# Up projections of the feed-forward halves as seven block products in place of eight

### What is the reference?

```python
D_MODEL = 1024
D_FF = ((8 * D_MODEL // 3 + 255) // 256) * 256
def swiglu(h, w1, w3, w2):
    return (jax.nn.silu(h @ w1) * (h @ w3)) @ w2
def half_ffn(x, j, s):
    h = modulate(rmsnorm(x, g[2 * s]), mod[:, 3 * s], mod[:, 3 * s + 1])
    y = swiglu(h, p['ffn_w1'][l, j], p['ffn_w3'][l, j], p['ffn_w2'][l, j])
    return x + 0.5 * mod[:, 3 * s + 2][:, None] * rmsnorm(y, g[2 * s + 1])
```

### Which lines change?

The up unit is treated as a 2 x 2 x 2 block product: w1 and w3 stacked give two row blocks, the 1024 features two inner halves, the 640 tokens two column halves. The eight half-size products are replaced by seven, in Winograd's form of Strassen's algorithm, each of 4 blocks x 3 passes = 12 matrix products of 320 columns. Four of the seven weight operands are sums or differences of weight quarters, made on DVE (128x512 each, four per unit), and four of the seven activation operands are sums or differences made once for each feed-forward half. The results of the seven products are combined with adds on DVE, partly in PSUM and partly out of it. Weights pass through a ring of 8 chunks; ACT writes the upper part of a chunk and POOL the lower. The hidden features are grouped 6, 6, 5 and 5 instead of 11 and 11, and each group has its 8 down units. The modulation blocks of w_mod get a buffer of their own, one to a unit. The Fori loops of these stages are unrolled, and semaphores that were one for each layer are shared by the layers. The token mixing is unchanged, apart from its buffers.

```diff
+GROUPS = (6, 6, 5, 5)
+FIRST_F = (0, 6, 12, 17, FT)
+GMAX = max(GROUPS)
+DCH = 3
+RING, CH = 8, 4 * P
+KH = KT // 2
+WINDOWS, STREAM, E0, DN, CLAIM_D, W_UP, W_DN, N_W = [], [], {}, {}, {}, {}, {}, 0
...
+for _g, _n in enumerate(GROUPS):
+    for _f in range(FIRST_F[_g], FIRST_F[_g] + _n):
+        WINDOWS.append(("up", _g, _f))
+        E0[_f] = len(STREAM)
+        W_UP[_f] = N_W
+        N_W += 1
+        STREAM += [("up", _f, _i) for _i in range(7)]
+    for _m, _p in [(0, 0), (1, 0), (0, 1), (1, 1)] + [(_m, _p) for _m in range(2, KT) for _p in range(2)]:
+        DN[_g, _m, _p] = len(STREAM)
+        STREAM.append(("down", _g, _m, _p))
+    for _m in range(KT):
+        WINDOWS.append(("down", _g, _m))
+        if _m % 2 == 0:
+            W_DN[_g, _m] = N_W
+            N_W += 1
...
+                    def lower(s, j):
+                        e = STREAM[j]
+                        w = entry_words(e)
+                        place, source = entry_ap(l, s, j), entry_source(l, s, j)
...
+                            pool.wait_ge(sig.hi_done, (N_ENT - 7 if s else 0) + j - 6)
+                        nc.gpsimd.tensor_tensor(place[:, 1, 0:w], source, place[:, 0, 0:w].bitcast(FP), ALU.subtract)\
+                            .then_inc(sig.lo_done, 1)
...
+                    def lower_sums(s):
+                        for i in range(4 * KH):
+                            t, k = T_ORDER[i]
+                            pool.wait_ge(sig.t_hi, (4 * KH if s else 0) + i + 1)
+                            nc.gpsimd.tensor_tensor(hc[:, 1, T_BLOCK[t], k, :], tdif[:, t, k, :],
+                                                    hc[:, 0, T_BLOCK[t], k, :].bitcast(FP), ALU.subtract)\
+                                .then_inc(sig.t_lo, 1)
...
+                    PRODUCTS = ((0, 0, True), (4, 2, True), (1, 1, True), (5, 0, False), (6, 3, True),
+                                (2, 2, False), (3, 3, False))
+                    def product(w, i, k, base):
+                        block, bank, opens = PRODUCTS[i]
+                        c = base + bank * BANK
+                        x = [hc[:, v, block, k, :] for v in range(2)]
+                        out = ps[:, c:c + HALF]
+                        mm(out, w[:, 0, k, :], x[0], start=opens and k == 0, stop=False, skip_group_check=True)
+                        mm(out, w[:, 0, k, :], x[1], start=False, stop=False, skip_group_check=True)
+                        return mm(out, w[:, 1, k, :], x[0], start=False, stop=k == KH - 1, skip_group_check=True)
+                    def up_products(s, f, base, i, w):
+                        u = UPB(s) + f + 1
+                        if i == 3:
+                            pe.wait_ge(sig.s1_done, u)
+                        if i == 5:
+                            pe.wait_ge(sig.w5_done, u)
+                        if i == 6:
+                            pe.wait_ge(sig.c22_done, u)
+                        for k in range(KH):
+                            last = product(w, i, k, base)
+                        last.then_inc(sig.ent_done, 1)
+                    def first_up(s, base):
+                        H, T = (2 * KT if s else 0) // 2, 4 * KH if s else 0
...
+                    def modulate_blocks(s):
+                        H, M, T = KT if s else 0, KT * s, 4 * KH if s else 0
+                        sums_of = iter(range(4 * KH))
+                        def upper_sum(count):
+                            for _ in range(count):
+                                i = next(sums_of)
+                                t, k = T_ORDER[i]
+                                act.wait_ge(sig.t_sub, T + i + 1)
+                                fn(hc[:, 0, T_BLOCK[t], k, :], tdif[:, t, k, :], ACT.Copy).then_inc(sig.t_hi, 1)
+                        for k in range(KT):
+                            act.wait_ge(sig.hmul_ready, M + k + 1)
+                            for c, cols in enumerate((slice(0, SEQ), slice(SEQ, NTOK))):
+                                last = fn(yT[:, k, cols], yT[:, k, cols], ACT.Identity,
                                           bias=modS[:, 3 * KT * s + k, c:c + 1])
+                            last.then_inc(sig.h_full, 1)
+                            act.wait_ge(sig.h_full, H + k + 1)
+                            if k < KH:
+                                last = fn(hc[:, 0, 0, k, :], yT[:, k, 0:HALF], ACT.Copy)
+                            else:
+                                last = fn(hc[:, 0, 1:3, k - KH, :], halves(yT[:, k, :]), ACT.Copy)
                             last.then_inc(sig.h_hi, 1)
-                    def ffn(s, j):
-                        def one(n, i2, f, count, per):
-                            act.wait_ge(sig.a_lo, i2 * per + (count + 1))
-                            act.wait_ge(sig.unit_done, i2 * 2 + UD(n))
-                            fn(halves(rstd[:, :]), acc(half(n)), ACT.Silu).then_inc(sig.silu_done, 1)
-                            act.wait_ge(sig.unit_evac, i2 * 2 + EV(n))
-                            fn(f, rstd[:, :], ACT.Copy).then_inc(sig.a_hi, 1)
+                            if 1 <= k <= KH:
+                                upper_sum(1)
+                            if k == KH:
+                                first_copy(s)
+                            elif k > KH:
+                                upper_sum(3)
+                        upper_sum(3)
+                        upper(s, 7)
+                    def first_copy(s):
+                        act.wait_ge(sig.ent_done, ENT(s) + 1)
+                        fn(gbuf[:, 0:HALF], ps[:, 0:HALF], ACT.Copy).then_inc(sig.s1_done, 1)
...
+                        hi = a2[:, 0]
...
+                            e, u = E0[x], UPB(s) + x
+                            if x:
+                                act.wait_ge(sig.a_lo, u)
+                                act.wait_ge(sig.ent_done, ENT(s) + e + 1)
+                                c = half(CLAIM[kind, g, x])
+                                fn(gbuf[:, 0:HALF], ps[:, c:c + HALF], ACT.Copy).then_inc(sig.s1_done, 1)
+                            upper(s, e + RING)
+                            upper(s, e + 1 + RING)
+                            upper(s, e + 2 + RING)
+                            act.wait_ge(sig.g_ready, 2 * u + 1)
+                            fn(gbuf[:, 0:HALF], gbuf[:, 0:HALF], ACT.Silu)
+                            upper(s, e + 3 + RING)
+                            upper(s, e + 4 + RING)
+                            upper(s, e + 5 + RING)
+                            act.wait_ge(sig.g_ready, 2 * u + 2)
+                            fn(gbuf[:, HALF:NTOK], gbuf[:, HALF:NTOK], ACT.Silu).then_inc(sig.silu_done, 1)
+                            upper(s, e + 6 + RING)
+                            act.wait_ge(sig.hid_ready, u + 1)
+                            fn(hi[:, x - FIRST_F[g], :], gbuf[:, :], ACT.Copy).then_inc(sig.a_hi, 1)
...
+                    def block_step(s, k):
                         if k < KT:
-                            for c, cols in parts:
-                                last = V.scalar_tensor_tensor(yT[:, k, cols], xT[:, k, cols], gs_all[:, s, k, c:c + 1],
-                                                              rstd[:, cols], ALU.mult, ALU.mult)
-                            last.then_inc(sig.hmul_ready, 1)
-                        if k:
-                            m = k - 1
-                            dve.wait_ge(sig.h_hi, KT * s + m + 1)
-                            for c, cols in parts:
-                                last = V.scalar_tensor_tensor(h2[:, 1, m, cols], yT[:, m, cols],
-                                                              modS[:, 3 * KT * s + m, c:c + 1],
-                                                              h2[:, 0, m, cols].bitcast(FP), ALU.add, ALU.subtract)
-                            last.then_inc(sig.h_ready, 1)
-                    def norm_in(s):
+                            scaled(s, k)
+                        if k == 0:
+                            return
+                        m, H = k - 1, KT * s
+                        dve.wait_ge(sig.h_hi, H + m + 1)
+                        y = halves(yT[:, m, :])
+                        if m < KH:
+                            V.tensor_tensor(hc[:, 1, 0, m, :], yT[:, m, 0:HALF], hc[:, 0, 0, m, :].bitcast(FP),
+                                            ALU.subtract).then_inc(sig.h_lo, 1)
+                            V.tensor_tensor(tdif[:, 0, m, :], y[:, 1, :], y[:, 0, :], ALU.subtract).then_inc(sig.t_sub, 1)
+                            return
+                        i = m - KH
+                        V.tensor_tensor(hc[:, 1, 1:3, i, :], y, hc[:, 0, 1:3, i, :].bitcast(FP), ALU.subtract)\
+                            .then_inc(sig.h_lo, 1)
+                        V.tensor_tensor(tdif[:, 1, i, :], y[:, 1, :], tdif[:, 0, i, :], ALU.subtract)\
+                            .then_inc(sig.t_sub, 1)
```

(150 more changed lines are left out.)

990 lines of the change are left out of this document (531 added, 459 removed).

### Where does the old version spend its time?

How to read it: one execution, slowest core, us unless ns; L and a number is a source line. 1 busy time by engine, 2 the same in 40 slices (tenths; PEclk the granted TensorE clock), 3 DMA queues, 4 the chain that set the end, 5 groups by cost and what they waited for, 6 DMA issues and landing times.

```text
span 3219.7 us, 50925 instructions
## 1 busy us (share of the span) xinstructions
PE 2961.4 (92%) x21012; PEld 2804.9 (87%) x21012; DVE 953.4 (30%) x1578; ACT 572.8 (18%) x970; POOL 1365.4 (42%) x1556
## 2 busy tenths in 40 slices
PE   6999999798888899999989999997988887999996
PEld 3999999698888799999979999996988886999996
DVE  3111111535455531011141101116246466210112
ACT  2000001312213421000130000013122145100011
POOL 1445445343222335544544454453332223555553
PEclk8999999899889899999989999998998998999998
DMA  7332332221112111233213323322111021112211
GB/s 265 131 126 89 131 128 87 93 68 34 43 40 92 53 53 64 79 131 130 90 74 130 124 92 131 126 81 88 56 44 45 28 105 40 66 62 88 78 58 60
DMA packets 46369, 281.85 MB, mean 88 GB/s; under 512 B 5088, under 2 KB 10720, under 8 KB 20512
## 3 DMA queue, kind: packets, MB, share of 16 engines
q1 hardware_dynamic: 39024, 259.43, 22.5%
q10 hardware_dynamic: 7216, 20.60, 1.7%
HBM read 270.04 MB, written 9.97 MB: 87 GB/s over the span
## 4 chain that ended last, share of the span: by engine, by line
PE 85%; DVE 7%; ACT 3%; issue 2%; DMA 1%; DVEq 0%; POOL 0%; ACTq 0%; SPq 0%
PE ps L527 26%; PE ps L529 25%; PE ps L528 25%; ACT rstd L970 2%; PE ps L753 1%; DVE rstd L1399 1%; PE ps L716 1%; PE ps L696 1%; ACT arena L970 1%; PE ps L559 1%; PE ps L736 1%; DVE arena L1387 1%; DMA first_raw<-in_w_mod 1%; PE ps L548 1%; PE ps L760 1%
## 5 line engine op out<-in xcount | busy, mean ns | idle before, releaser
L477 POOL TENSOR_SCALAR wsplit<-raw 128x512 fp32r<-128x512 f32 (+2 forms) x776 | 451.4, 608 | 1814.2 <-issue 788.6
L527 PE MATMUL ps<-h,wsplit 128*128 128x320 f32 (+1 forms) x3488 | 1105.8, 317 | 71.3 <-DVE rstd L1399 32.4
L529 PE MATMUL ps<-h,wsplit 128*128 128x320 f32 (+1 forms) x3488 | 1086.4, 311 | 0.0
L528 PE MATMUL ps<-h,wsplit 128*128 128x320 f32 (+1 forms) x3488 | 1086.3, 311 | 0.0
L482 POOL TENSOR_TENSOR wsplit<-raw,wsplit 128x512 fp32r<-128x512 f32 (+2 forms) x776 | 920.5, 1217 | 0.0
L527 PEld LDWEIGHTS ps<-h,wsplit 128*128 128x128 f32 (+1 forms) x3488 | 662.7, 190 | 111.0 <-DVE rstd L1399 57.6
L528 PEld LDWEIGHTS ps<-h,wsplit 128*128 128x128 f32 (+1 forms) x3488 | 662.8, 190 | 0.0
L529 PEld LDWEIGHTS ps<-h,wsplit 128*128 128x128 f32 (+1 forms) x3488 | 661.7, 190 | 0.0
L527 PE MATMUL ps<-hidden,wsplit 128*128 128x320 f32 x1408 | 435.8, 310 | 3.6 <-issue 3.6
L529 PE MATMUL ps<-hidden,wsplit 128*128 128x320 f32 x1408 | 435.1, 309 | 0.0
L528 PE MATMUL ps<-hidden,wsplit 128*128 128x320 f32 x1408 | 435.0, 309 | 0.0
(11 more groups left out here) (172 smaller groups left out, 2412.9 us busy)
## 6 DMA issues: line engine op xcount, KB each, us to landing
raw<-in_w SPq DMA_DIRECT2D x88, 1024.0 KB, 6.3
raw<-in_w_mod SPq DMA_DIRECT2D x60, 1024.0 KB, 4.8
raw<-in_w SPq DMA_DIRECT2D x64, 704.0 KB, 4.0
raw<-in_w_in SPq DMA_DIRECT2D x30, 1024.0 KB, 4.8
first_raw<-in_w_mod SPq DMA_DIRECT2D x12, 1024.0 KB, 4.9
raw<-in_w_out SPq DMA_DIRECT2D x8, 768.0 KB, 4.4
spill<-xT ACTq DMA_DIRECT2D x2, 2560.0 KB, 7.6
xT<-spill ACTq DMA_DIRECT2D x2, 2560.0 KB, 10.4
```

The source lines that it names most:

```text
L477: nc.gpsimd.tensor_scalar(w[:, 0, at], src[:, at], 1.0, 1.0, ALU.mult, ALU.mult)\
L527: mm(out, w[0], x[0], start=first, stop=False)
L528: mm(out, w[0], x[1], start=False, stop=False)
L529: return mm(out, w[1], x[0], start=False, stop=last)
```

### How fast was the old version?

| what | us |
|---|---|
| median of 3 runs | 3221.74 (3220.85 to 3222.95) |
| the profiled execution | 3221.46, span 3219.7 |
| PE busy | 2961.4 (92% of the span) |
| DVE busy | 953.4 (30%) |
| ACT busy | 572.8 (18%) |
| POOL busy | 1365.4 (42%) |
| lines 527 to 529 in the chain that ended last | 26%, 25% and 25% of the span |

### Faster or slower?

New time over old: 0.978, so faster.

| | before | after |
|---|---|---|
| median of 4 runs, us | 3222.08 (3220.85 to 3222.95) | 3150.74 (3148.69 to 3153.68) |
| span of the profiled execution, us | 3219.7 | 3148.5 |
| PE busy, us | 2961.4 | 2856.7 |
| DVE / ACT / POOL busy, us | 953.4 / 572.8 / 1365.4 | 1647.8 / 1140.4 / 1515.3 |

The changed kernel is faster: the ratio of its time to that of before is 0.978, with a 95% interval of 0.9763 to 0.9796. That is 71 us, less than half of the 155 us that 1056 products fewer are worth at 0.1467 us each.

A forecast was written before the change was run, and what follows sets the result against it. The prediction took PE to bound the feed-forward halves. Its terms, 155 - 45 - 15 - 35 - 8 = 52 us gained, gave about 3170 us; predicted 3168 us, range 3095 to 3235, faster 0.80.

The forecast's parts named there:

- 155 us for the products: Feed-forward up units: 12 products fewer in each of 88 units, 1056 x 0.1467 = 155 us off PE's path.
- Units without modulation at 13.5 to 14 us, a loss of 45 us: The 32 up units without modulation: DVE's added work holds each to 13.5 to 14 us, returning about 45 us.
- Units with modulation lose 15 us: The 56 up units with modulation, roughly 15 us of PE work: DVE nearly keeps up, a loss of about 15 us.
- Later starts, 35 us: Start of each feed-forward half: activation sums and POOL's lower parts delay it some 8 to 10 us, 35 us for four.
- Changes between up and down, 8 us: Feed-forward halves: twice as many changes between up and down units cost about 8 us.
- The way to a slower end: All up units run in DVE's 15 to 16 us round, DVE and POOL slowing each other: 3265 us; slower 0.16.

### Why the kernel became faster by less than its products, and where the prediction stood

**The cause of the result.** Each of 88 up units runs 84 matrix products in place of 96, and PE is what the loops wait for. With one of the seven block products computed twice in 84 of the units, so that these have 96 again, the kernel took 3288.5 us and not 3150.7: the 12 products of these units are worth 138 us, and without them the change loses 2%. Against that stands a later start of each feed-forward half: from DVE's first scaling of the activations to the last read-out of the first up unit, the four starts took 178.3 us in place of 96.5. Half of these 81.8 us, 41.2 us, is the lower parts of the activation sums on POOL: made 16 columns wide in place of 320, they left a kernel of 3113.9 us. They cost so much because DVE slows beside them: its part of a start took 28.9 us with them and 20.7 us with the narrow ones.

**The forecast** was 3168 us (3095 to 3235), faster; measured were 3150.7 us. The direction and the mechanism, fewer products at nearly full price and part of the gain paid back through DVE and POOL, held. That the number came close is luck in part: the losses in the units were forecast far too high, the losses in the starts far too low, and they nearly cancelled.

- *155 us for the products.* Right. 84 x 12 x 0.1467 = 148 us in the test with one product computed twice, 138 measured; the rest is mostly the wait of the next point, which the added products hide.
- *Units without modulation at 13.5 to 14 us, a loss of 45 us.* Failed. They repeat every 12.3 to 12.8 us, and the loss over all 32 of them is about 9 us. The step took every SBUF operation of DVE to run beside POOL, 1.5 us for a sum of 512 columns and 1.87 us for the 640-wide ones, 9.7 us a unit. Measured are 6.13 us: two sums at 1.45 and 1.47 us, two at 0.71 and 0.76, the 640-wide ones at 0.92 and 0.82. POOL must wait for ACT to write the upper part of each chunk, 2.95 us at a stretch, and three of DVE's six operations fall into that gap. The price of a collision (1.87 us in place of 0.83 for 640 columns, read before the change) was near enough for the sums, how often it happens was not.
- *Units with modulation lose 15 us.* Failed. They went from 16.43 to 13.97 us, 2.46 us each and so 0.70 us more than twelve products are worth. Before, PE waited 48 times some 0.7 us, 32.4 us in all, for DVE to free the half of PSUM that followed a modulation block. The change gives the block a spare bank of its own unit, and those waits are gone. With the twelve products put back, these units still took 15.73 us in place of 16.43. This gain is part of the change but not of the seven products (the waits are seen in the traces, and no run took the spare bank away); over 56 units it is about 39 us (an estimate, 56 x 0.70).
- *Later starts, 35 us.* The mechanism was right, the size less than half: 81.8 us, and 88.8 us with the 7.0 us by which the products of the four first units got shorter. The step gave 8 to 10 us a half without a working and did not name there the collision that it had just priced for the loop. There it is at its worst: POOL's gaps for ACT are 1.67 us, and DVE's two scalings take 2.23 us in place of 1.01. It also left out that the weight sums for the second unit stand ahead of the first unit's running sum on DVE, for which PE waits 5.0 us a half. Putting them behind it shortened the starts by 15.1 us and the kernel by only 4.4.
- *Changes between up and down, 8 us.* The changes between groups cost nothing: in a half without modulation, eight down units of 5.28 us and the next up unit's 12.32 us make 54.56 us, and the trace has 54.6 us. What costs is the last group of down units of each half, 13.7 us in all: DVE waits for ACT's first square of the norm ahead of a read-out, PE waits 2.39 us for DVE, and in two halves part of the products then run at a lower clock. No run removed this.
- *The way to a slower end*, DVE and POOL in each other's way all the time, a round of 15 to 16 us: it did not come about. A collision that lasts is seen in the starts, not in the loop.

Put together, 52 us were forecast. By the same terms about 155 - 9 + 39 - 89 - 14 - 10 = 72 us are accounted for (the 39 is the estimate above, the 10 is what was lost outside starts and loops); the span became 71.2 us shorter.

**What stays open.** With the activation sums nearly left out, the starts are still 32.2 us longer than before. In them lie a second pass of ACT over each activation block, the weight sums for the second unit and the serial end of the first unit; which of them costs how much was not separated. The 9.8 us elsewhere (3.9 us ahead of the first start, 3.6 us in the first token mixing, 2.8 us between the two layers, the rest within 0.4 us) were not followed up.

### What carries over to other kernels?

Trading PE work for sums on other engines pays the full price of the products only where those engines finish inside PE's round; look at the steady loop and at its first round apart, because what is hidden in the one is bare in the other, and a start that is paid once for each stage can eat half of the gain. When DVE and POOL both work on SBUF, price a collision from a row and then count how many of the operations will really meet: a wait of POOL for a third engine is free room for DVE. An order that shortens one wait has to be checked one unit further, since the same work may only have moved. And where a change makes a unit shorter, look at what stands in the other engines' order between two of its read-outs: it may have been hidden only by the unit's length.

### What did the runs show of the hardware that was not expected?

- The cost of running beside POOL is not the same for all DVE work. A 512-wide tensor_tensor takes 0.68 us alone and up to 1.78 us beside POOL in the unit shown; the 640-wide multiplication, also with two SBUF operands, took 1.01 us in the unit shown, though POOL was busy throughout; operations with one operand in PSUM took 0.49 us in either case.
- A narrow instruction on POOL is far from free: with 16 columns a tensor_tensor took it 0.42 us where it ran singly in the kernel with the activation sums nearly left out (0.46 us on average), with 320 columns 0.86 us at its shortest in the changed kernel (1.15 us on average).
- In the start of the second half of layer 0 PE's mean granted clock was 0.84 before, 0.60 after and 0.73 with POOL's part narrowed, between the levels of 1.2 GHz (0.5) and 2.4 GHz (1.0). In the changed kernel PE waited 17.1 of its 42.5 us.
